# Convolution taps, head normalisation and last rows moved between engines in a two-layer trunk

### What does this kernel compute?

```python
def rms_norm(x, g):
    return x * rsqrt(mean(x * x, axis=-1) + EPS) * g

def even_mixer(h, ...):                  # layer 0
    q, k, v, f_pre, glu_in = split(h @ w_in)
    att = forgetting_attention(q, k, v, log_sigmoid(f_pre + b_f))   # 8 heads of 64
    a, gate = split(glu_in)
    u = a * sigmoid(gate)                                           # 512 channels
    u = causal_depthwise_conv(u, dw_w, dw_b)                        # 31 taps
    u = silu(layer_norm(u, cln_g, cln_b))
    return concatenate([att, u]) @ w_out

def odd_mixer(h, ...):                   # layer 1, 8 heads of 128
    ...
    nq = w_inter * (n . q) + sum(w_intra)
    hh = num / maximum(abs(nq), exp(-m_t))
    hc = sigmoid(o) * hh
    hc = rms_norm(hc, hnorm_g)           # head by head
    return hc @ w_out

x = x + even_mixer(rms_norm(x)); x = x + swiglu(rms_norm(x))        # dense
x = x + odd_mixer(rms_norm(x));  x = x + moe_swiglu(rms_norm(x))    # top 2 of 8 experts
out = rms_norm(x, final_norm_g)
```

### Which lines change?

VectorE's share of the last chunk falls from 14 taps to 7, TensorE's rises from 17 to 24, made in six heads rather than four. VectorE starts its own sum of that chunk with the bias, and one addition joins it with TensorE's sum in the seventh head; ScalarE's biased copy goes. The idle-filling matmuls in the heads are cut to three in one head; those ahead of the turning of the norms go to none at layer 0's second norm, and from 6 to 15 at layer 1's first. In layer 1's heads the variance goes from VectorE to GpSimd, the rescaling from VectorE to ScalarE one turn later, and the denominator reads its bank directly, with max(-nq, e) and then max(nq, .) in place of a copy, an absolute value and a maximum. At the end, the second tile is multiplied by the gain ahead of its norm's factor, and then scaled in halves by VectorE and ScalarE.

```diff
...
     for half in range(2):
         front.append([(wide(l1_w_out, half * TILE, TILE), 0, TILE)])
     T_OUT0, T_PAIR = 5, 7
-    PE_TAPS = 17
+    PE_TAPS = 24
     VECTOR_TAPS = 4 * TAPS - PE_TAPS
     T_DOWN = T_PAIR + PAIRS
     T_U = T_DOWN + DOWNS
...
         conv_tap = sem("conv_tap")
         diag_ready = sem("diag_ready")
         conv_pe = sem("conv_pe")
         wfsplit_ready = sem("wfsplit_ready")
         qk_ready = sem("qk_ready")
         qk_copied = sem("qk_copied")
...
         y_added = sem("y_added")
         moe_done = sem("moe_done")
         fin_ready = sem("fin_ready")
+        xg_last = ye[0:P, :]
         stored = sem("stored")
 
         def slot(t):
...
             all_rounds(sp, load_round)
             for t in range(TT):
                 sp.wait_ge(fin_ready, t + 1)
+                if t == 1:
+                    sp.wait_ge(sq_done, TT * 5 + 1)
                 sp.dma_start(out[0, t * P:(t + 1) * P, :], xn[:, t, :]).then_inc(stored, 16)
             sp.wait_ge(stored, 16 * TT)
 
...
             pool.memset(v_aug[:, :, :, P:P + 1], 1.0).then_inc(pads_ready, 1)
             rstd_of_norm(2)
             zeros = hT[:, 0:4, :].rearrange("p a b -> p (a b)")
+            pool.wait_ge(xn_ready, 2 * 3)
             pool.memset(zeros, 0.0).then_inc(zeros_ready, 1)
             pool.wait_ge(zeros_ready, 1)
             for r in range(ROUNDS):
...
             pool.dma_start(y_slots[0, NE - 1, 0:16, :], zeros[0:16, :]).then_inc(ye_stored, 16)
             pool.wait_ge(ye_stored, 16)
             for h in range(H):
+                pool.wait_ge(hsq_ready, TT * h + TT)
+                pool.tensor_scalar(S3(32)[:, :, h], S3(31)[:, :, h], 1.0 / P, EPS, ALU.mult, ALU.add).then_inc(hvar_ready, 1)
                 pool.wait_ge(hvar_ready, h + 1)
                 pool.tensor_tensor(S3(33)[:, :, h], S3(32)[:, :, h], minus_half[:, 0:TT], ALU.pow).then_inc(hrstd_ready, 1)
             rstd_of_norm(3)
...
                                accum_out=S3(6)[:, 1, h:h + 1]).then_inc(exp_ready, 1)
                 if h >= 1:
                     copy_turned(h - 1)
-                if h == 4:
-                    act.wait_ge(conv_pe, 1)
-                    act.activation(conv[:, NC4 - 1, :], ps[4][:, 0:T], ACT.Identity,
-                                   bias=prm[:, C_DWB + NC4 - 1:C_DWB + NC4]).then_inc(conv_biased, 1)
                 if h == 7:
                     act.wait_ge(lnc_ready, 1)
                     act.activation(lnsq, lnc, ACT.Square).then_inc(lnsq_ready, 1)
...
                     act.activation(c1_hi[:, k, :], ps[(7, 0, 7, 4)[p]][:, (k % 2) * T:(k % 2 + 1) * T], ACT.Copy,
                                    scale=prm[:, C_HN + k:C_HN + k + 1]).then_inc(hchi_ready, 1)
 
-            for h in range(H + 2):
+            for h in range(H + 3):
                 if h == 6:
                     heads_hi(0)
                 if h < H:
...
                                    bias=S3(16)[:, 1, h:h + 1]).then_inc(dec_ready, 1)
                 if h == 7:
                     heads_hi(1)
-                if h >= 2:
+                if h >= 3:
+                    act.wait_ge(hrstd_ready, h - 2)
+                    for t in range(TT):
+                        v = hc[:, t, (h - 3) * P:(h - 2) * P]
+                        act.activation(v, v, ACT.Copy, scale=S3(33)[:, t, h - 3:h - 2]).then_inc(hn_ready, 1)
+                if 2 <= h < H + 2:
                     for t in range(TT):
                         act.wait_ge(hc_ready, TT * (h - 2) + t + 1)
                         cols = slice((h - 2) * P, (h - 1) * P)
...
 
             all_rounds(act, one_round)
             norm_squares(4)
+            act.wait_ge(moe_done, 5)
+            act.wait_ge(rstd_ready, TT * 4 + 2)
+            act.activation(xn[:, 1, 512:1024], xg_last[:, 512:1024], ACT.Copy, scale=ss[:, 2, 1:2]).then_inc(sq_done, 1)
 
 
         @block.vector
...
                     j, c = (n // 2, n % 2) if paired else (n - 2 * TAPS, 2)
                     if n >= 3 * TAPS:
                         j, c = n - 3 * TAPS + PE_TAPS, NC4 - 1
-                    if n == 3 * TAPS:
-                        dve.wait_ge(conv_biased, 1)
                     w = dww[:, j * NC4 + c:j * NC4 + c + 1]
                     if n in (0, 2 * TAPS):
                         dve.wait_ge(u_ready, 1 + c // 2)
-                    if j == 0:
-                        dve.tensor_scalar(conv[:, c, :], upad[:, c, 0:T], w, prm[:, C_DWB + c:C_DWB + c + 1],
+                    if j == 0 or n == 3 * TAPS:
+                        dve.tensor_scalar(conv[:, c, :], upad[:, c, j:j + T], w, prm[:, C_DWB + c:C_DWB + c + 1],
                                           ALU.mult, ALU.add).then_inc(conv_tap, 1)
                     else:
                         dve.wait_ge(conv_tap, n - 1 if paired else n)
                         dve.scalar_tensor_tensor(out=conv[:, c, :], in0=upad[:, c, j:j + T], scalar=w,
                                                  in1=conv[:, c, :], op0=ALU.mult, op1=ALU.add).then_inc(conv_tap, 1)
 
-            LATE = (8, 8, 8, 8, 7, 7)
+            LATE = (7, 7, 7, 6, 6, 6)
             EARLY = VECTOR_TAPS - sum(LATE)
             for n in range(N_OUT0):
                 lo(n + SPLITS - 1)
...
                 fox_max(h)
                 if h < len(LATE):
                     conv_taps(EARLY + sum(LATE[:h]), EARLY + sum(LATE[:h + 1]))
+                if h == 6:
+                    dve.wait_ge(conv_tap, VECTOR_TAPS)
+                    dve.wait_ge(conv_pe, 1)
+                    dve.tensor_tensor(conv[:, NC4 - 1, :], conv[:, NC4 - 1, :], ps[4][:, 0:T], ALU.add).then_inc(conv_tap, 1)
                 if h == 7:
-                    dve.wait_ge(conv_tap, VECTOR_TAPS)
+                    dve.wait_ge(conv_tap, VECTOR_TAPS + 1)
                     dve.wait_ge(ln_mean, 1)
                     dve.tensor_tensor(lnc, conv, ps[3][:, 0:T].unsqueeze(1).broadcast_to([P, NC4, T]),
                                       ALU.subtract).then_inc(lnc_ready, 1)
...
 
             dve.wait_ge(enm_ready, 1)
             dve.wait_ge(og_ready, 4)
-            for i in range(H + 3):
+            for i in range(H + 1):
                 if i < H:
                     dve.wait_ge(dec_ready, i + 1)
                     if i >= 2:
...
                     dve.wait_ge(num_ready, h + 1)
                     o = ps[5 + h % 2][:, :].rearrange("p (t d) -> p t d", t=TT)
                     nq = o[:, :, P]
-                    link(dve.tensor_copy(S3(22)[:, :, h], nq))
-                    link(dve.scalar_tensor_tensor(out=S3(23)[:, :, h], in0=S3(22)[:, :, h], scalar=-1.0, in1=S3(22)[:, :, h],
+                    link(dve.scalar_tensor_tensor(out=S3(23)[:, :, h], in0=nq, scalar=-1.0, in1=S3(21)[:, :, h],
                                                   op0=ALU.mult, op1=ALU.max))
-                    link(dve.tensor_tensor(S3(24)[:, :, h], S3(23)[:, :, h], S3(21)[:, :, h], ALU.max))
+                    link(dve.tensor_tensor(S3(24)[:, :, h], nq, S3(23)[:, :, h], ALU.max))
                     link(dve.reciprocal(S3(25)[:, :, h], S3(24)[:, :, h]))
                     for t in range(TT):
                         cols = slice(h * P, (h + 1) * P)
                         dve.scalar_tensor_tensor(out=hc[:, t, cols], in0=o[:, t, 0:P], scalar=S3(25)[:, t, h:h + 1],
                                                  in1=og[:, t, cols], op0=ALU.mult, op1=ALU.mult).then_inc(hc_ready, 1)
-                if 2 <= i < H + 2:
-                    h = i - 2
-                    dve.wait_ge(hsq_ready, TT * h + TT)
-                    dve.tensor_scalar(S3(32)[:, :, h], S3(31)[:, :, h], 1.0 / P, EPS, ALU.mult, ALU.add).then_inc(hvar_ready, 1)
-                if i >= 3:
-                    h = i - 3
-                    dve.wait_ge(hrstd_ready, h + 1)
-                    for t in range(TT):
-                        v = hc[:, t, h * P:(h + 1) * P]
-                        dve.tensor_scalar(v, v, S3(33)[:, t, h:h + 1], None, ALU.mult).then_inc(hn_ready, 1)
             lo(N_OUT1 + 2)
             heads_lo(2)
             heads_lo(3)
...
                 add_rows(before, t, moe_done)
 
             dve.wait_ge(gfin_in, 16)
-            norm_scale(4)
+            norm_var(4, 0)
+            dve.wait_ge(moe_done, 4)
+            dve.tensor_tensor(xg_last, xres[:, 1, :], gfin[:, :], ALU.mult).then_inc(moe_done, 1)
+            norm_var(4, 1)
+            dve.wait_ge(rstd_ready, TT * 4 + 1)
+            dve.scalar_tensor_tensor(out=xn[:, 0, :], in0=xres[:, 0, :], scalar=ss[:, 2, 0:1], in1=gfin[:, :],
+                                     op0=ALU.mult, op1=ALU.mult).then_inc(fin_ready, 1)
+            dve.wait_ge(rstd_ready, TT * 4 + 2)
+            dve.wait_ge(moe_done, 5)
+            dve.tensor_scalar(xn[:, 1, 0:512], xg_last[:, 0:512], ss[:, 2, 1:2], None, ALU.mult).then_inc(fin_ready, 1)
 
 
         @block.tensor
...
                 for t in range(TT):
                     if i:
```

(13 more changed lines are left out.)

### What did one profiled run look like?

How to read it: one execution, slowest core, us unless ns; L and a number is a source line. 1 busy time by engine, 2 the same in 40 slices (tenths; PEclk the granted TensorE clock), 3 DMA queues, 4 the chain that set the end, 5 groups by cost and what they waited for, 6 DMA issues and landing times.

```text
span 1453.5 us, 18001 instructions
## 1 busy us (share of the span) xinstructions
PE 1420.7 (98%) x7384; PEld 1203.4 (83%) x7384; DVE 1143.2 (79%) x955; ACT 938.9 (65%) x840; POOL 71.2 (5%) x96
## 2 busy tenths in 40 slices
PE   7999999999999999999999999999999999999997
PEld 6977999988887788888888888888888888888885
DVE  5895555544756888888898898888888889888996
ACT  4434444334554677877777777787787777777774
POOL 6000000003001100000000000000000000001300
PEclk9999999999999999999999999999999999999999
DMA  8621555458633899999999999999999999999990
GB/s 275 220 64 59 163 185 174 176 180 314 239 136 124 315 412 402 381 405 376 368 387 379 376 377 383 386 362 394 375 375 398 375 382 367 384 387 363 410 349 31
DMA packets 156770, 443.54 MB, mean 305 GB/s; under 512 B 7840, under 2 KB 44920, under 8 KB 156680
## 3 DMA queue, kind: packets, MB, share of 16 engines
q1 hardware_dynamic: 152040, 425.47, 77.5%
q0 software_dynamic: 4496, 16.32, 2.9%
q10 hardware_dynamic: 144, 0.52, 0.1%
HBM read 427.02 MB, written 15.27 MB: 304 GB/s over the span
## 4 chain that ended last, share of the span: by engine, by line
PE 94%; DVE 3%; ACT 1%; issue 1%; DMA 1%; SPq 0%; POOL 0%; POOLq 0%; DVEq 0%; ACTq 0%
PE bank L1937 21%; PE bank L1917 14%; PE bank L1920 14%; PE bank L1913 14%; PE bank L1584 8%; PE bank L1586 8%; PE bank L1585 8%; PE bank L1949 2%; PE bank L1513 1%; PE bank L1695 1%; PE bank L1666 1%; DMA ring<-in_l_w_in_dram 1%; DVE l_w L1063 0%; PE bank L1881 0%; ACT l_w L771 0%
## 5 line engine op out<-in xcount | busy, mean ns | idle before, releaser
L1370 DVE TENSOR_TENSOR w_lo<-ring,w_hi 128x2048 fp32r<-128x2048 f32 x336 | 767.7, 2290 | 105.8 <-ACT w_hi L945 58.0
L945 ACT ACTIVATE w_hi<-ring 128x2048 fp32r<-128x2048 f32 x336 | 634.7, 1914 | 80.2 <-PE bank L1937 41.3
L1913 PE MATMUL bank<-w_hi,x_hi 128*128 128x512 f32 x896 | 244.6, 395 | 0.0
L1917 PE MATMUL bank<-w_hi,x_lo 128*128 128x512 f32 x896 | 240.1, 390 | 0.4 <-DVE x_lo L1428 0.4
L1920 PE MATMUL bank<-w_lo,x_hi 128*128 128x512 f32 x896 | 239.7, 389 | 0.0
L1063 DVE TENSOR_TENSOR l_w<-ring,l_w 128x2048 fp32r<-128x2048 f32 x62 | 142.2, 2294 | 115.3 <-ACT l_w L771 115.1
L1917 PEld LDWEIGHTS bank<-w_hi,x_lo 128*128 128x128 f32 x896 | 168.1, 188 | 36.7 <-DVE x_lo L1428 0.9
L1920 PEld LDWEIGHTS bank<-w_lo,x_hi 128*128 128x128 f32 x896 | 168.2, 188 | 35.3
L1913 PEld LDWEIGHTS bank<-w_hi,x_hi 128*128 128x128 f32 x896 | 164.5, 188 | 31.3
L771 ACT ACTIVATE l_w<-ring 128x2048 fp32r<-128x2048 f32 x62 | 118.5, 1913 | 68.0 <-PE bank L1584 54.7
L1584 PE MATMUL bank<-n_hi,l_w 128*128 128x256 f32 x544 | 152.7, 281 | 2.3 <-DVE n_lo L1055 1.1
(11 more groups left out here) (310 smaller groups left out, 1325.7 us busy)
## 6 DMA issues: line engine op xcount, KB each, us to landing
ring<-in_l_e_gate_dram SPq DMA_DIRECT2D x56, 2048.0 KB, 10.4
ring<-in_l_e_up_dram SPq DMA_DIRECT2D x56, 2048.0 KB, 10.5
ring<-in_l_e_down_dram SPq DMA_DIRECT2D x56, 2048.0 KB, 11.2
ring<-in_l_w_in_dram SPq DMA_DIRECT2D x12, 1024.0 KB, 8.1
ring<-in_l_w_gate_dram SPq DMA_DIRECT2D x11, 1024.0 KB, 5.3
ring<-in_l_w_up_dram SPq DMA_DIRECT2D x11, 1024.0 KB, 7.8
ring<-in_l_w_in_dram SPq DMA_DIRECT2D x5, 2048.0 KB, 9.1
ring<-in_l_w_down_dram SPq DMA_DIRECT2D x5, 2048.0 KB, 8.0
```

What stands on the lines that cost most here:

```text
L945: act.activation(split_view(w_hi, u), unit_view(s, u), ACT.Copy).then_inc(hi_ready, 1)
L1370: dve.tensor_tensor(split_view(w_lo, u), unit_view(s, u), split_view(w_hi, u).bitcast(F32), ALU.subtract).then_inc(lo_ready, 1)
L1913: pe.matmul(o, x_hi[:, k, :], w[0][:, kk, :], start=(k == 0), stop=False)
L1917: pe.matmul(o, x_lo[:, k, :], w[0][:, kk, :], start=False, stop=False)
```

### What were the times without the change?

| | |
|---|---|
| time, median of 3 runs | 1453.11 us (1453.04 to 1453.63) |
| profiled execution | 1455.25 us, span 1453.5 us |
| TensorE (PE) busy | 1420.7 us, 98% |
| VectorE (DVE) busy | 1143.2 us, 79% |
| ScalarE (ACT) busy | 938.9 us, 65% |
| GpSimd (POOL) busy | 71.2 us, 5% |
| chain that ended last | PE 94%, DVE 3%, ACT 1% |

### What was predicted before the run?

VectorE's pace was taken to bound both layers' heads, with ScalarE probably the limit afterwards in layer 1. Savings of 6.5 + 2 + 0.7, about 9 us, taken a little less, gave 1445 us, range 1441 to 1450.

### Faster or slower?

Change in run time: -0.29%.

The changed kernel took 1448.54 us (median of 8 runs, 1447.29 to 1449.98) against 1453.26 us for the kernel before beside it (8 runs): a ratio of 0.9971, 95% interval 0.9961 to 0.9981. That is 4.7 us less.

The account below looks back on a forecast made before the run.

Parts of the forecast that it names:

- Layer 0's heads: Layer 0's attention: VectorE paces at 0.515 us a tap, TensorE keeps up; seven taps less save 6 to 7.5 us.
- Layer 1's heads: Layer 1's attention: VectorE sets the pace at 2.23 us; freed, ScalarE probably limits near 2 us; 2 us counted.
- The last rows: End of the kernel: the 1.29 us operation becomes two halves side by side behind an earlier product, saving 0.7 us.
- The fillings of the norms: Turns of the norms: more filling at one norm and none at another, counted as nothing together.
- The rival: Layer 0's six heads: TensorE's clock falls without filling, some 1.7 us each; 10 us cancel the gain, 1455; slower given 0.06.

### Why the time fell, and where the prediction was wrong

**The main cause.** TensorE's queue, worked through in the order of the program, sets the pace of layer 0's heads, before and after. The change takes 7.37 us of idle-filling matmuls out of it (8.04 to 0.67 us) and puts seven more taps in, 3.03 us at 1.73 us for four: 4.34 us net, against 4.7 us measured for the whole kernel. With only the old filling put back into the changed kernel, VectorE's work untouched, the way from the first scores to the centred sum grew from 31.89 to 39.23 us, and the kernel took 1456.53 us, 1.0013 of the kernel before. With only the old last rows put back it stayed at 31.89 us, and the one time taken was 1448.39 us, on the same chip.

**The filling could not simply be cut.** With that cut as the only change to the kernel before, the time did not fall (1455.52 against 1454.37 us); with the taps moved and the filling kept it did not fall either (1456.53). In the traced execution of the first of these TensorE came to wait for VectorE's taps, busy for 1.91 of 3 us, and then its granted clock was 0.51, its lower level of 1.2 GHz, for 21 us; all ten executions had a lower mean clock (0.990 to 0.995) than the kernel before (0.996 to 0.999). In the changed kernel TensorE was busy for 27.00 us of the 27 from 85 to 112 us, at a clock of 1.00: it did not come to wait, as VectorE, with seven taps less, was ahead of it. So each half of the edit alone gained nothing, and the gain came with both.

The Trainium skill, in TensorE: Matmul & The Clock Gate, What's actually happening, says that the slow clock is the default and that activity releases it. The run with the filling cut agrees in that the clock of 0.51 came behind a stretch in which TensorE had waited; it does not bear out the release, as TensorE was busy for 20.80 of the 21 us at that clock.

**Layer 0's heads, predicted 6 to 7.5 us.** At the centred sum, where the heads end for the chain, the traces show 5.9, of which 1.65 us is a fall of the clock at the start of the heads in the profiled execution before: an execution of the kernel before with more filling at layer 1's first norm, and so with the same heads, had no fall there and needed 36.22 us from the first scores to the centred sum in place of 37.87. Without it the gain is 4.3 us. The step that failed is the one that took VectorE's 0.515 us a tap as the pace and had TensorE keep up with four taps a head. VectorE ended its taps at 106.4 us, near the 106.8 reckoned, and had its sum at 107.4, but four taps are 1.73 us of TensorE's time, a head 4.41 us (1.74 scores, 1.73 taps, 0.33 turning, 0.61 values) against VectorE's 4.06 or 3.54, and TensorE reached the mean's matmuls only at 109.47. The chain before said so: its pieces from 79.34 to 117.12 us were all TensorE's. The wait for ScalarE's biased copy, which the prediction also took off the path, was VectorE's (1.88 us) and not on it. The centred sum was forecast for 109.7 to 111 us and came at 111.31, on another engine's count.

**Layer 1's heads, predicted 2 us.** They gave 0.8 us (from first exponential to first output product 18.12 us before, 17.32 after), and 0.3 us of it went in the output projection (from its first product to the turn of the next norm 23.18 us before and 23.51 after). Right was that VectorE is freed; mis-sized was the limit that takes over. It is not ScalarE's own work, 1.9 us a head and near the 2 us reckoned, but a loop, ScalarE's squares, GpSimd's variance and power, ScalarE's rescaling, at 2.38 us a head with 0.49 us of ScalarE waiting for GpSimd, longer than VectorE's 2.23 before. Of the 0.8 us, 0.6 lie behind the last head's weighting (2.81 us to the first output product before, 2.22 after). These are no accidents of one execution: the three traces of kernels with this part of the change have 17.30 to 17.32 us and 23.51, the three without it 18.11 to 18.12 and 23.18. No run has the part alone.

**The last rows, predicted 0.7 us.** They cost: last addition to end took 7.80 us before and 8.10 after. The term was right for the engines and left out the stores and what the early product does to GpSimd. The second tile was ready 0.65 us sooner (4.11 us after the last addition in place of 4.76), but from there to the end it took 3.99 us in place of 3.04. The two stores had been issued 2.0 us apart and landed after 2.6 us each; now they were issued 0.5 us apart, and the slower took 3.5 us. The first store was late because the first tile's power took 1.56 us in place of 0.58 while VectorE multiplied two arrays in on-chip memory; with the last rows as before it was 0.58 us again and the stretch 7.85 us. The loss repeats: 8.09 us in a second trace with the new last rows, 7.78 to 7.85 in four with the old ones. How it divides between the late first store and the overlap of the two stays open. The Trainium skill, in SBUF — State Buffer, SBUF: two separate sides, says that a VectorE instruction with two such inputs and a GpSimd instruction that reads from that memory lock each other out of a shared pair of ports for a whole instruction. The trace agrees: the power's result came 0.45 us after the product ended at 1440.65.

**The fillings of the norms, predicted as nothing.** The list was misread by one place: layer 0's second norm did not change. With the 15 at layer 1's first norm a stretch at a clock of 0.61 was gone; from the last product before the norm to the first behind it 13.71 us became 12.75 after, and 13.12 with that edit alone in the kernel before. All four traces with the 15 have 12.74 to 13.12 us, at a clock of 1.00; the two with six have 13.71 at 0.61 and, in the kernel with only the filling of layer 0's heads cut, 14.33 at 0.56. The times with that edit alone do not settle it (0.9991 of the kernel before, 0.9981 to 1.0001).

**The rival** was that the clock falls in each of the heads without filling, at some 1.7 us each. It did not in the changed kernel's profiled execution, but did in the kernel with only the filling cut. What it missed is that the change fills TensorE with taps: it was never idle from 85 to 112 us. Where the clock did fall it was no 1.7 us in each head, but one fall of 21 us.

**The sum.** About 9 us were counted, 1445 us was given, and 4.7 us came. The range held the time; of its terms the heads of both layers were too large and the last rows had the wrong sign. That the time fell inside the range is in part luck, as the largest term was worked out on an engine that did not set the pace. The two traces differ by 6.7 us, as the profiled execution before, which at 1455.25 us was longer than any of the eight beside the changed kernel (1452.98 to 1454.48), held the fall of 1.65 us. Without that it is 5.05 us; the other 0.35 us to the 4.7 lie within the spread of the executions. Among what takes from the gain, the experts took 0.3 us longer after (950.98 us from the first product to the last outputs' copy, 950.68 before); two further traces of kernels with the new heads and two without them agree to 0.1 us. The cause of it stays open.

### What carries over to other kernels?

Where the chain follows one engine without a gap, sum that engine's queue first: another engine's pace per turn decides nothing until it is the longer one, and matmuls that only fill time are work like any other there. Filling can be replaced by real work moved over from the next limit; cut alone, it can give the gain back as a lower clock. When work is moved off an engine, follow the whole loop it joins, not the sum of each engine's own time.

### What was not expected of the hardware?

GpSimd's power of one number in each partition took 1.56 us in place of 0.58 beside VectorE's 1.23 us product of two arrays. And the granted clock fell to 0.51 for 21 us after a stretch with 1.91 us of matmuls in 3 us, its longest empty time 1.29 us, and stayed there while TensorE was busy for 20.80 us of the 21; in the profiled execution before, a fall to 0.53 came behind an empty time of 0.89 us ahead of the first scores, and in another execution with the same instructions there it did not come.
